# Folding a norm's shift into the rounded halves of its output, and shorter fillers, in a decoder-stack kernel

### What is the reference?

```python
def _modulate(x, shift, scale):
    return _rms(x) * (1 + scale) + shift
...
xl = xl + mod_l[5] * _conv_ffn(_modulate(xl, mod_l[3], mod_l[4]), ffn_w_in[layer], ...)
...
def _layer_norm_2(x, g, b):
    ...
    return ((xf - mu) * lax.rsqrt(var + LN_EPS)).astype(x.dtype) * g + b
...
x = _layer_norm_2(DN_ALPHA * x + h, ln_gain[i, 0], ln_bias[i, 0])
f = _swiglu(x, ...)            # even layer: swiglu; odd layer: mixture of experts
x = _layer_norm_2(DN_ALPHA * x + f, ln_gain[i, 1], ln_bias[i, 1])
```

### What was edited?

`modulate` without `weights` and `layer_norm` with `feeds` are rewritten. DVE now multiplies block, scale and `rstd` in one scalar_tensor_tensor. ACT writes `x_lead` directly as Identity(scaled) + shift, without the sum in between. DVE writes `x_rest` as (scaled + shift) - lead, in one instruction. In `modulate` the whole sum `h` is no longer written at all. In `layer_norm` the sum `x` is needed later; ACT writes it as a second Identity, for block k-4 behind lead k from k = 4 on, and the last four behind the last lead. The last weight unit of the opening is cut by ACT behind lead 1 (before: ahead of everything) and by DVE behind block 3's scaled and block 2's rest. The fillers go from 17 to 8, and from 10 to 5 at three places.

```diff
@@ modulate @@
+        folded = feeds and not weights
...
+        def leads_of_sums(act):
+            C = cuts[feeds]
+            act.eng.wait_ge(sem(f"mods{layer}_ready"), 2)
+            for k in range(KD):
+                for n, (t0, s) in enumerate(segs):
+                    G.wait(act.eng, "scaled", len(segs) * k + n + 1)
+                    ins = nc.scalar.activation(C.x_lead[:, k, t0 - c0:t0 - c0 + T], tmp[:, k, t0 - c0:t0 - c0 + T],
+                                               ACT.Identity, bias=shift_of(k, s))
+                ins.then_inc(C.G["x_lead"], 1)
+                if k == 1:
+                    C.lead(act, C.buffers - 1)
...
+                for k in range(KD):
+                    for t0, s in segs:
+                        at = slice(t0 - c0, t0 - c0 + T)
+                        nc.vector.scalar_tensor_tensor(tmp[:, k, at], x[:, k, t0:t0 + T],
+                                                       mods[:, layer, (shift + 1) * 8 + k, s:s + 1], rstd[:, at],
+                                                       ALU.mult, ALU.mult).then_inc(G["scaled"], 1)
+                    if k:
+                        rests_of_sums(dve, k - 1)
+                    if k == 3:
+                        cuts[feeds].rest(dve, cuts[feeds].buffers - 1)
@@ layer_norm, vector @@
+                def rest_of_sum(k):
+                    C.G.wait(dve.eng, "x_lead", k + 1)
+                    nc.vector.scalar_tensor_tensor(C.x_rest[:, k, :], cen[:, k, :], b[:, which, k:k + 1],
+                                                   C.x_lead[:, k, :].bitcast(F32), ALU.add, ALU.subtract)\
+                      .then_inc(C.G["x_rest"], 1)
...
@@ layer_norm, scalar @@
+                for k in range(KD):
+                    G.wait(act.eng, "scaled", k + 1)
+                    nc.scalar.activation(C.x_lead[:, k, :], cen[:, k, :], ACT.Identity, bias=b[:, which, k:k + 1])\
+                      .then_inc(C.G["x_lead"], 1)
+                    if k == 1:
+                        C.lead(act, C.buffers - 1)
+                    if k >= 4:
+                        sum_out(k - 4)
+                for k in range(KD - 4, KD):
+                    sum_out(k)
+                return
@@ calls @@
-    add(modulate("ffn0_mod", 0, 0, 3, done("mix0_out", "x"), 6, "ffn0_up", held=17))
+    add(modulate("ffn0_mod", 0, 0, 3, done("mix0_out", "x"), 6, "ffn0_up", held=8))
...
-    add(modulate("ffn1_mod", 1, T, 3, done("mla_out", "x"), 6, "ffn1_up", held=10))
+    add(modulate("ffn1_mod", 1, T, 3, done("mla_out", "x"), 6, "ffn1_up", held=5))
...
-    add(layer_norm("ln1", done("swa_out", "x"), 0, (6, 7), "swiglu_up", held=10))
+    add(layer_norm("ln1", done("swa_out", "x"), 0, (6, 7), "swiglu_up", held=5))
...
-    add(layer_norm("ln2", done("swiglu", "x"), 1, (0, 1), "nsa_in", held=10))
+    add(layer_norm("ln2", done("swiglu", "x"), 1, (0, 1), "nsa_in", held=5))
```

More of the change, by code:

```diff
@@ L521, in modulate @@
         W = NTOK - c0
-        G = Signals("norm", name, square=KD, added=0 if alone else 5, var=KD if alone else 3, std=1, scaled=KD, h=KD * (2 if c0 == 0 else 1))
+        folded = feeds and not weights
         segs = [(0, 0), (T, 1)] if c0 == 0 else [(T, 1)]
+        G = Signals("norm", name, square=KD, added=0 if alone else 5, var=KD if alone else 3, std=1,
+                    scaled=KD * len(segs) if folded else KD, h=0 if folded else KD * len(segs))
         sq, std, rstd, tmp = carve(4 * W, W, W, KD * W)
@@ L564, in scalar @@
             inverse_root(act, rstd, std, ps[:, bank, 0:W], "eps6").then_inc(G["std"], 1)
-            if feeds and not weights:
-                cuts[feeds].lead(act, cuts[feeds].buffers - 1)
+            if folded:
+                leads_of_sums(act)
+                return
             def feed(k):
@@ L587, in scalar, with shift_of, rests_of_sums @@
                 feed(KD - 1)
+        def shift_of(k, s):
+            return mods[:, layer, shift * 8 + k, s:s + 1]
+        def leads_of_sums(act):
[9 more added lines that the diff above has]
+                    C.lead(act, C.buffers - 1)
+        def rests_of_sums(dve, k):
+            C = cuts[feeds]
+            C.G.wait(dve.eng, "x_lead", k + 1)
+            for t0, s in segs:
+                at = slice(t0 - c0, t0 - c0 + T)
+                ins = nc.vector.scalar_tensor_tensor(C.x_rest[:, k, at], tmp[:, k, at], shift_of(k, s),
+                                                     C.x_lead[:, k, at].bitcast(F32), ALU.add, ALU.subtract)
+            ins.then_inc(C.G["x_rest"], 1)
         def tensor(pe):
@@ L595, in vector @@
             G.wait(dve.eng, "std", 1)
-            with_inputs = feeds and not weights
+            if folded:
+                dve.eng.wait_ge(sem(f"mods{layer}_ready"), 2)
+                for k in range(KD):
+                    for t0, s in segs:
+                        at = slice(t0 - c0, t0 - c0 + T)
+                        nc.vector.scalar_tensor_tensor(tmp[:, k, at], x[:, k, t0:t0 + T],
[5 more added lines that the diff above has]
+                        cuts[feeds].rest(dve, cuts[feeds].buffers - 1)
+                rests_of_sums(dve, KD - 1)
+                return
             for k in range(KD):
@@ L599, in vector @@
                   .then_inc(G["scaled"], 1)
[L600 to L606, removed]
         norms[name] = dict(act=squares, pe=sums, dve=adds)
@@ L1693, in layer_norm @@
         cen = cen.rearrange("p (k t) -> p k t", k=KD)
+        g = col("ln2_g").rearrange("p (n k) -> p n k", n=4)
+        b = col("ln2_b").rearrange("p (n k) -> p n k", n=4)
         made = Progress()
@@ L1737, in vector @@
             G.wait(dve.eng, "square", KD)
+            if feeds:
+                C = cuts[feeds]
+                def rest_of_sum(k):
+                    C.G.wait(dve.eng, "x_lead", k + 1)
+                    nc.vector.scalar_tensor_tensor(C.x_rest[:, k, :], cen[:, k, :], b[:, which, k:k + 1],
+                                                   C.x_lead[:, k, :].bitcast(F32), ALU.add, ALU.subtract)\
+                      .then_inc(C.G["x_rest"], 1)
+                for k in range(KD):
+                    nc.vector.scalar_tensor_tensor(cen[:, k, :], cen[:, k, :], g[:, which, k:k + 1], rstd,
+                                                   ALU.mult, ALU.mult).then_inc(G["scaled"], 1)
+                    if k:
+                        rest_of_sum(k - 1)
+                    if k == 3:
+                        C.rest(dve, C.buffers - 1)
+                rest_of_sum(KD - 1)
+                return
             for k in range(KD):
                 nc.vector.tensor_tensor(cen[:, k, :], cen[:, k, :], rstd, ALU.mult).then_inc(G["scaled"], 1)
[L1740 to L1746, removed]
         def scalar(act):
@@ L1756, in scalar, with sum_out @@
             if feeds:
[L1757 to L1764, removed]
+                C = cuts[feeds]
+                def sum_out(k):
+                    nc.scalar.activation(x[:, k, T:NTOK], cen[:, k, :], ACT.Identity, bias=b[:, which, k:k + 1])\
+                      .then_inc(G["x"], 1)
+                for k in range(KD):
+                    G.wait(act.eng, "scaled", k + 1)
[7 more added lines that the diff above has]
+                    sum_out(k)
+                return
             for k in range(KD):
@@ L1768, in scalar @@
                                      bias=b[:, which, k:k + 1]).then_inc(G["x"], 1)
[L1769 to L1772, removed]
         norms[name] = dict(act=lambda act, n: None, pe=means, dve=adds)
```

### Where does the old version spend its time?

One profiled execution on the slowest core, in us unless ns is written; L12 is line 12 of the kernel. 1 busy time (PEld: TensorE's weight loads), 2 busy tenths in 40 slices (PEclk: granted clock), 3 DMA queues, 4 the chain that ended last, 5 costly groups with the idle time before them and its releaser, 6 DMA issues.

```text
span 2764.0 us, 39486 instructions
## 1 busy us (share of the span) xinstructions
PE 2661.0 (96%) x14426; PEld 2183.1 (79%) x14426; DVE 1899.4 (69%) x2512; ACT 1515.8 (55%) x2207; POOL 18.2 (1%) x20
## 2 busy tenths in 40 slices
PE   7988999999998999979999999999999999999998
PEld 3755777888654999969999867888888888888887
DVE  2677545543258676575555656789898988989896
ACT  3223532222255544355444345678787877878785
POOL 0000000000000000000000100000000000000000
PEclk9998999999999999999999999999999999999999
DMA  6654243222220345314554222599899989989894
GB/s 258 230 212 183 76 153 137 92 102 96 92 76 31 137 168 183 138 57 156 182 185 155 107 77 99 207 348 380 339 372 353 368 347 369 351 339 376 346 371 168
DMA packets 80692, 581.53 MB, mean 210 GB/s; under 512 B 8896, under 2 KB 10176, under 8 KB 10176
## 3 DMA queue, kind: packets, MB, share of 16 engines
q1 hardware_dynamic: 80576, 579.90, 55.6%
HBM read 578.82 MB, written 1.05 MB: 210 GB/s over the span
## 4 chain that ended last, share of the span: by engine, by line
PE 87%; DVE 8%; ACT 3%; issue 1%; DMA 1%; POOL 0%; ACTq 0%; SPq 0%; DVEq 0%
PE ps L297 7%; PE ps L2519 7%; PE ps L298 7%; PE ps L299 7%; PE ps L2521 7%; PE ps L2520 7%; PE ps L2546 4%; PE ps L2548 4%; PE ps L2547 4%; PE ps L1151 3%; PE ps L1150 3%; PE ps L1152 3%; DVE parts L272 2%; PE ps L360 1%; PE ps L415 1%; PE ps L316 1%
## 5 line engine op out<-in xcount | busy, mean ns | idle before, releaser
L272 DVE TENSOR_TENSOR parts<-ring,parts 128x1024 fp32r<-128x1024 f32 x294 | 357.5, 1224 | 415.3 <-ACT parts L263 401.3
L263 ACT ACTIVATE parts<-ring 128x1024 fp32r<-128x1024 f32 x294 | 307.8, 1054 | 465.7 <-PE ps L299 199.4
L297 PE MATMUL ps<-parts 128*128 128x256 f32 (+1 forms) x1472 | 475.7, 323 | 7.9 <-DVE arena L1224 4.6
L298 PE MATMUL ps<-parts 128*128 128x256 f32 (+1 forms) x1472 | 470.0, 319 | 0.0
L299 PE MATMUL ps<-parts 128*128 128x256 f32 (+1 forms) x1472 | 469.8, 319 | 0.0
L2744 DVE TENSOR_TENSOR parts<-ring,parts 128x1024 fp32r<-128x1024 f32 x280 | 331.9, 1219 | 12.0 <-ACT parts L2587 0.4
L2587 ACT ACTIVATE parts<-ring 128x1024 fp32r<-128x1024 f32 x280 | 291.9, 1061 | 54.2 <-PE ps L2521 47.3
L297 PEld LDWEIGHTS ps<-parts 128*128 128x128 f32 x1472 | 280.9, 191 | 43.2 <-issue 9.2
L2519 PE MATMUL ps<-parts 128*128 128x512 f32 x752 | 296.8, 395 | 1.7 <-DVE parts L2744 1.7
L299 PEld LDWEIGHTS ps<-parts 128*128 128x128 f32 x1472 | 281.0, 191 | 19.8
L298 PEld LDWEIGHTS ps<-parts 128*128 128x128 f32 x1472 | 281.0, 191 | 19.3 <-issue 0.2
(11 more groups left out here) (400 smaller groups left out, 4701.7 us busy)
## 6 DMA issues: line engine op xcount, KB each, us to landing
ring<-in_stream_dram SPq DMA_DIRECT2D x380, 1024.0 KB, 5.6
h<-in_stream_dram SPq DMA_DIRECT2D x112, 1024.0 KB, 7.2
arena<-in_stream_dram SPq DMA_DIRECT2D x56, 1024.0 KB, 7.0
x<-in_x_dram SPq DMA_DIRECT2D x1, 2048.0 KB, 8.0
tab<-in_table_dram SPq DMA_DIRECT2D x1, 1724.5 KB, 10.3
out_dram<-x SPq DMA_DIRECT2D x4, 256.0 KB, 2.5
tab<-in_table_dram SPq DMA_DIRECT2D x1, 184.5 KB, 2.8
arena<-in_table_dram SPq DMA_DIRECT2D x1, 144.0 KB, 13.7
```

Of the source, the lines that this page charges most:

```text
L263: nc.scalar.activation(self.w_lead[:, self.buffer(g)], units(ring[:, n % NS, :])[:, g % UPS], ACT.Copy)\
L272: nc.vector.tensor_tensor(self.w_rest[:, self.buffer(g)], units(ring[:, n % NS, :])[:, g % UPS], self.w_lead[:, self.buffer(g)].bitcast(F3 ...
L297: nc.tensor.matmul(dst, wl[:, k, :], xl, start=(k == 0), stop=False)
L298: nc.tensor.matmul(dst, wl[:, k, :], xr, start=False, stop=False)
```

### How fast was the old version?

| | us |
|---|---|
| median of three runs | 2767.38 |
| the profiled execution, its own time | 2765.88 |
| its span, first to last instruction | 2764.0 |
| PE busy | 2661.0 (96%) |
| DVE busy | 1899.4 (69%) |
| ACT busy | 1515.8 (55%) |
| POOL busy | 18.2 (1%) |

### Faster or slower?

Change in run time: +0.16%.

The changed kernel took 2772.12 us (median of 20 runs), the kernel before 2767.35 us (20 runs). One of the changed kernel's runs was slow, 3352.5 us at a granted clock of 0.746; the ratio leaves it out and is 1.0016, with a 95% interval of [1.0010, 1.0023], which is about +4.4 us. The forecast was +3.6, 2771.0. The profiled execution took 2769.82 us, its span is 2768.0 (before 2764.0).

A forecast was written before the change was run, and what follows sets the result against it. TensorE, holding 87% of the chain, was taken as the bound. Terms 0 (ffn0_mod) - 0.6 (ffn1_mod) - 0.6 (ln1) + 3.1 (ln2) + 1.7 (clock) = +3.6 us gave 2771.0 against the 2767.38 median; range 2765.0 to 2775.0.

The forecast's parts named there:

- Prices: New DVE products and ACT Identities with one pointer each cost 0.40 us per issue.
- ln2: At ln2 the last sum stands at 9.8 us instead of 6.7, delaying POOL, DVE and PE by 3.1 us.
- The clock term: Behind PE's 5 us stop at ln2, lowered clock loses 1.7 us of full-clock work.
- rival 4: At ln2 the postponed sums delay nothing, if POOL's wait were covered; 2766.2 us, chance 0.06.
- ln1: The opening at ln1 waits at the fourth rest and still ends 0.6 us earlier.
- nothing gained: At ffn0_mod DVE replaces ACT as the bound; the opening ends at 354.5 against 354.45 before.
- ffn1_mod: The opening at ffn1_mod, shaped like ln1's, ends 0.6 us earlier.
- their cover of PE's clock is a rival below: At all four places, removing 24 fillers (10.6 us) is priced only by the rests; clock loss is left to rival 2.
- granted clock below 1.00 appears inside the openings: In the four places' openings, a sign that would show the forecast wrong; no size given.
- rival 2: Slower: thinner openings from ffn0_mod to ln2 lose the clock; the range ends just below it at 2775.0; chance 0.20.
- Rivals 1 and 3: 1: pointers free, clock holds at ln2, 2765.2, chance 0.14. 3: all places' fillers were the path, 2759.9, chance 0.04.

The follow-up runs named there:

- b: The kernel before with the new norm and 5 fillers at ln2 only; ratio to the kernel before 1.0022.
- h: The changed kernel with the old number of fillers (17, 10, 10 and 10); ratio to the kernel before 1.0014.
- c: The changed kernel with POOL's memsets waiting for swiglu's last x instead of ln2's; ratio to the kernel before 0.9984, repeated 0.9988.
- j: Against best, DVE's weight rest at the three 256-wide places stands behind scaled block 5 instead of 3; ratio to the kernel before 0.9987.
- d: The kernel before with POOL's memsets waiting for swiglu's last x instead of ln2's; ratio to the kernel before 1.0016.
- d_again: The same program as d run a second time with nothing edited; ratio to the kernel before 1.0009.
- g: The changed kernel with each sum written behind the next block's lead from the second block on; one run, 2773.19 us.
- best: The changed kernel with POOL's early wait for swiglu's last x and the old number of fillers; ratio to the kernel before 0.9996, repeated 0.9994.
- a: The changed kernel with ln2 alone given the old norm and 10 fillers; ratio to the kernel before 1.0009.

### Why was the prediction right, and where it was not?

- **Prices: right.** 478 ns and one product per 0.40 us on DVE; 0.40 per issue on ACT (five sums took 2.10 us at ln2). The Trainium skill, page "ScalarE: Activation LUTs", section "What ACT_TABLE_LOAD costs", puts a pointer at about 93 ns, and the rows agree: 400 ns without, about 497 with one, 586 with two.
- **ln2: right, in mechanism and size.** Forecast t = 9.8 us for the last sum and +3.1 for POOL, DVE and PE; measured 9.83 and +3.08, stop 5.01 for about 5. The clock term was 1.7; it measured 1.5 in both profiles of the changed kernel and 2.9 and 3.1 in b and h. What decides between the two sizes was not settled. That POOL's wait is the whole cause is shown by c, where the stop and the fall behind it are gone. One sentence ahead of the prediction is wrong: the zeroed areas do *not* lie where ln2 reads. So the wait itself was not needed, and what rival 4 describes, a POOL that delays nothing, takes one changed line.
- **ln1: right.** -0.6 forecast, -0.55 measured, with the stop of 0.95 us for the fourth rest; j shows that DVE's weight rest ahead of it made that stop.
- **ffn0_mod: "nothing gained" holds with the clock held** (18.73 in h, 18.78 before). DVE runs almost without idle time and PE stops 0.56 to 1.75 us at each of the first four blocks. The fall adds 0.5: most of the slow matmuls stand where PE would have waited for DVE.
- **ffn1_mod: the place went wrong.** The step that failed is "their cover of PE's clock is a rival below", that is, taking the clock as held in the openings. I had -0.6 there; it is +0.9 (19.14 against 18.23), and without the fall it would be -0.5 (17.72). The prediction named "granted clock below 1.00 appears inside the openings" as a sign that it is wrong, and the sign appeared at two of the four places. So rival 2, the slower one, came true there, but at 0.5 and 1.4 us: it stood above the range's end of 2775.0 because it reckoned with three openings at 1.7 us each, and no run shows that. One of the rows that it read for the clock says less than it took it for. The stretch from 158 to 162, with the clock at 1.00, has a fall in four other profiles (c, d, d_again, h) of the same code; this is c:

```profile
158.00:162.00 4.00, 2.81 (x8) 2.25 (x9) 4.00 (x6) 2.40 (x5) 0.00 (x0) 0.71 0.00 0
```

  The Trainium skill, "TensorE: Matmul & The Clock Gate", section "HAM oscillation — how this bites in real kernels", tells of bursts of about 2 us with waits of 3 to 5 us between them, each wait bringing the lower clock back. That section doesn't cover these openings: their longest stops are 1.75 and 0.95 us, and the clock fell behind them all the same. Nor do the stops tell ffn1_mod from ln1: both have those of 0.33 and 0.95 us (0.74 for 0.33 at ln1 in g), and in all six profiles with the new norm and few fillers at both, ffn1_mod fell and ln1 held.
- **Why the total still fits.** The fall at ffn1_mod cost nothing net: from ffn0_mod to ln1 the changed kernel needs 0.2 us less than before. Behind ffn1_mod the kernel before loses 1.7 us more at 1208 to 1212, and the changed one does not. Then the tail adds 1.6 us (a fall at 1636 to 1644 costs 2.8 instead of 1.4). Leaving out the start, which varies by itself, the profiles give +5.3 us; the ratio says +4.4 [2.8, 6.4]. The forecast of +3.6 is inside, and that is partly luck. In the stretches that hold the four places it was +3.6 against a measured +3.6, but made up otherwise: ln2 came to +4.4 instead of +4.8, and the two ffn places with what follows them to -0.2 instead of -0.6. The tail's +1.6 was forecast by nothing.
- **Rivals 1 and 3** are out by the prices and by PE's 5.01 us for DVE.

The same reckoning, columns without the start, gives for c -3.1 (ratio -4.4), for d +4.1 (+4.4), for best -1.2 (-1.1), for b +6.8 (+6.1), for a +4.0 (+2.5), for j -3.0 (-3.6). Only h doesn't fit (+11.4, ratio +3.9).

What stays open: why the clock in some kernels' tails falls for longer (in d for about 14 us instead of under 4, where PE does small fp32 products behind ln3), and why ffn1_mod's opening falls and ln1's doesn't. The tail's length repeated wherever a kernel was profiled twice; what sets it was not tried.

### What carries over to other kernels?

When work is postponed off one consumer's path, list everyone who waits for the postponed thing: here nobody on TensorE needed the sum, but GpSimd did, DVE stood behind GpSimd, and the loss (3.1 us and the clock) was larger than all the gains. Before pricing such a wait, ask whether it is needed at all; moving GpSimd's wait to the data it really shares turned a kernel of 1.0016 into one of 0.9984 (0.9988 the second time). The same line in the kernel before shortened its place by 1.5 us and gave no faster kernel. And effects of 2 to 5 us in 2767 must be read in the places that were touched, with a repeat, because what the clock costs outside of them moves by as much.

### What did the runs show of the hardware?

- The granted clock fell inside openings whose stops were short: at ffn1_mod to 0.50 behind stops of 0.59, 0.33 and 0.95 us, in all six profiles with few fillers there and in none of the eight with the old number; in g at ln2, behind 0.73 and 0.96. At ln1 and ln2 it held with 0.53, 0.33 and 0.95.
- The same stop in the same program can bring a fall or not. Behind the 1.99 us stop at ffn1_mod's end the clock fell in 8 of 14 profiles; of the changed kernel's two profiles one has it (0.76 from 942 to 946) and the other doesn't (1.00), and so it is with c's two. Behind the stop of 1.39 us at ln2 there was no fall, in the kernel before and in a.
- Falls do not simply add up: with the new norm the stretch from ffn0_mod to ln1 took 919.8 to 920.0 us with the falls in both openings (923.15 once), and 919.4 to 920.3 us without them, with other falls up to 280 us later.
- The 5 us stop cost 1.5 us of clock twice and about 3 us twice.
- A memset of 64x4096 fp32 on GpSimd took 3.51 us, whether DVE stood still (the changed kernel) or was busy for part of it (c).
